# Two-layer streaming encoder step: the start of the weight stream and the sums of squares of the four norms

## The edit

The first weight chunk and the first four x tiles come, and are split, in halves; the x halves are issued by ScalarE's queue. TensorE runs eight ones matmuls into an unused bank at the beginning. GpSimd's sums of squares are gone: ScalarE squares and VectorE adds, for all four norms. In the first norm the squares of all eight pairs are taken after ScalarE's work on group one, added by VectorE in three additions of four tiles each between its subtractions for group two, and summed over the partitions after the second chunk of group two, in eight matmuls. In the other norms each pair is squared and added behind the gain of the same pair.

```diff
+WARM = 8
...
-        squares_dim = [v_bd[:, 0:2, :], v_bd[:, 2:4, :]]
+
+        def x_squares(j):
+            return v_bd[:, 2 * j:2 * j + 2, :] if j < 4 else k_bd[:, 2 * j - 8:2 * j - 6, :]
...
-        START_ORDER = ((0, 0, 2), (1, 2, 6), (2, 6, 8), (3, 8, 8))
-        POOL_PAIRS = 5
+        START_ORDER = ((1, 2, 6), (2, 6, 8), (3, 8, 8))
+        HALF_CW = CW // 2
...
-            for kk in range(CH):
+            sp.dma_start(raw[:, 0, 0:CW // 2], w[0, :, 0:CW // 2]).then_inc(sem("raw_half"), 16)
+            sp.dma_start(raw[:, 0, CW // 2:CW], w[0, :, CW // 2:CW]).then_inc(landed[0], 16)
+            for kk in range(1, CH):
...
-                    if ready is not None:
-                        pe.wait_ge(ready[0], ready[1] + ready[2](kk))
-                    pe.wait_ge(low_ready, n * CH + kk + 1)
+                    halved = n == G_INA and kk == 0
+                    if halved:
+                        pe.wait_ge(x_low_ready, 1)
+                        pe.wait_ge(sem("half_low"), 1)
+                    else:
+                        if ready is not None:
+                            pe.wait_ge(ready[0], ready[1] + ready[2](kk))
+                        pe.wait_ge(low_ready, n * CH + kk + 1)
                     for k2 in range(CK):
+                        if halved and k2 == CK // 2:
+                            pe.wait_ge(x_low_ready, 2)
+                            pe.wait_ge(low_ready, 1)
...
-                pe.wait_ge(sum_ready, POOL_PAIRS + 8 * i)
-                out = ps[:, 6 if i == 0 else 4, 0:T]
+                pe.wait_ge(sum_ready, 1 + 7 * i)
                 if i == 0:
-                    pe.wait_ge(sem("dim_squares"), 1)
-                    for u in range(2):
-                        pe.matmul(out, ones[:, :], squares_dim[1][:, u, :], start=u == 0, stop=False)
-                pe.matmul(out, ones[:, :], acc2[:, 0, :], start=i > 0, stop=False)
+                    for f in range(2):
+                        for u in range(4):
+                            last = pe.matmul(ps[:, 4 + f, T:T + T // 2], ones[:, :],
+                                             v_bd[:, u, T // 2 * f:T // 2 * (f + 1)], start=u == 0, stop=u == 3)
+                    last.then_inc(ss_ready, 1)
+                    return
+                out = ps[:, 4, 0:T]
+                pe.matmul(out, ones[:, :], acc2[:, 0, :], start=True, stop=False)
                 pe.matmul(out, ones[:, :], acc2[:, 1, :], start=False, stop=True).then_inc(ss_ready, 1)
...
-            def pairs(base, count, moving, first_ready=None, apart=False, lead=0, window=None):
-                group(base, base % 2, moving, ready=first_ready, apart=apart, lead=lead, window=window)
-                if apart:
-
-                    pe.wait_ge(mean_ready, 1)
-                group(base + 1, (base + 1) % 2, moving, apart=apart, lead=lead)
+            def pairs(base, count, moving, first_ready=None, apart=False, lead=0, windows=(None, None)):
+                group(base, base % 2, moving, ready=first_ready, apart=apart, lead=lead, window=windows[0])
+                group(base + 1, (base + 1) % 2, moving, apart=apart, lead=lead, window=windows[1])
...
+            for _ in range(WARM):
+                pe.matmul(ps[:, 7, 0:P], ones[:, :], ones[:, :], start=True, stop=True)
+            pairs(G_INA, IN_A, X, x_tiles(0), apart=True, windows=(None, sum_after(0, 1)))
...
+            act.dma_start(resid[:, 0:2, :], ins["x"][:, 0:2, :]).then_inc(sem("x_half"), 16)
             act.dma_start(gains[:, :, :], ins["gains"]).then_inc(sem("gains_landed"), 16)
+            act.dma_start(resid[:, 2:4, :], ins["x"][:, 2:4, :]).then_inc(x_landed[0], 16)
...
+            def square_resid(i, j):
+
+                if j >= 2:
+                    act.wait_ge(sum_ready, 1 + 7 * (i - 1) + j - 1)
+                act.activation(spare if j else acc2, resid[:, 2 * j:2 * j + 2, :], ACT.Square)\
+                   .then_inc(sem("resid_squared"), 1)
...
+                    square_resid(i_norm, j)
...
+            act.wait_ge(sem("raw_half"), 16)
+            act.copy(w_high[:, 0, 0:HALF_CW], raw[:, 0, 0:HALF_CW]).then_inc(sem("half_high"), 1)
+            act.wait_ge(sem("x_half"), 16)
+            gain_high(0, 0)
+            act.wait_ge(landed[0], 16)
+            act.copy(w_high[:, 0, HALF_CW:CW], raw[:, 0, HALF_CW:CW]).then_inc(high_ready, 1)
+            act.wait_ge(x_landed[0], 16)
+            gain_high(0, 1)
...
+            def square_x(j0, j1):
+                for j in range(j0, j1):
+                    act.activation(x_squares(j), resid[:, 2 * j:2 * j + 2, :], ACT.Square).then_inc(sem("x_squared"), 1)
+
+            square_x(0, 4)
             high(1, 0)
+            square_x(4, 6)
             high(1, 1)
+            square_x(6, 8)
+            high(1, 2)
+            high(1, 3)
             norm(0)
             low_copy(0, 0)
-            body(1)
+            high(2, 0)
+            high(2, 1)
             low_copy(1, 1)
...
+            def add_x_squares(i):
+
+                dve.wait_ge(sem("x_squared"), 4 + 2 * i)
+                four, more = v_bd[:, 0:4, :], (v_bd[:, 4:8, :], k_bd[:, 0:4, :], k_bd[:, 4:8, :])[i]
+                ins_ = dve.tensor_tensor(four, four, more, ALU.add)
+                if i == 2:
+                    ins_.then_inc(sum_ready, 1)
+                else:
+                    link(ins_)
+
             def evac_apart(n, odd, out, rows=P, first=False):
 
                 if first:
 
                     low(1, 0)
+                    add_x_squares(0)
+                    low(1, 1)
+                    add_x_squares(1)
+                    add_x_squares(2)
+                    low(1, 2)
+                    low(1, 3)
+                    norm(0)
                     dve.wait_ge(chunk_used, CH)
-                    low(1, 1)
-                    norm(0)
+                elif n == 1:
+                    low(2, 0)
+                    dve.wait_ge(chunk_used, 2 * CH)
+                    low(2, 1)
...
+            def add_squares(i, j):
+
+                if j == 0:
+                    return
+                dve.wait_ge(sem("resid_squared"), 8 * (i - 1) + j + 1)
+                if j >= 2:
+                    dve.wait_ge(sum_ready, 1 + 7 * (i - 1) + j - 1)
+                dve.tensor_tensor(acc2, acc2, spare, ALU.add).then_inc(sum_ready, 1)
...
+                    dve.tensor_scalar(mean_sq.rearrange("p (f t) -> p f t", f=2), ps[:, 4:6, T:T + T // 2], 1.0 / D, EPS,
+                                      ALU.mult, ALU.add).then_inc(mean_ready, 1)
+                else:
+                    dve.tensor_scalar(mean_sq, ps[:, 4, 0:T], 1.0 / D, EPS, ALU.mult, ALU.add).then_inc(mean_ready, 1)
...
+                    add_squares(i_norm, j)
...
+            dve.wait_ge(sem("half_high"), 1)
+            dve.tensor_tensor(w_low[:, 0, 0:HALF_CW], raw[:, 0, 0:HALF_CW], w_high[:, 0, 0:HALF_CW].bitcast(F32),
+                              ALU.subtract).then_inc(sem("half_low"), 1)
+            dve.wait_ge(sem("x_half"), 16)
+            gain_low(0, 0, 1)
+            dve.wait_ge(high_ready, 1)
+            dve.tensor_tensor(w_low[:, 0, HALF_CW:CW], raw[:, 0, HALF_CW:CW], w_high[:, 0, HALF_CW:CW].bitcast(F32),
+                              ALU.subtract).then_inc(low_ready, 1)
+            dve.wait_ge(x_landed[0], 16)
+            gain_low(0, 1, 2)
...
-            for j in range(POOL_PAIRS, 8):
-                r = resid[:, 2 * j:2 * j + 2, :]
-                first = j == POOL_PAIRS
-                link(dve.tensor_tensor(squares_dim[first], r, r, ALU.mult))
-                if not first:
-                    last = dve.tensor_tensor(squares_dim[1], squares_dim[1], squares_dim[0], ALU.add)
-                    if j < 7:
-                        link(last)
-            last.then_inc(sem("dim_squares"), 1)
...
-            def sum_squares(i, first_group=None):
-
-
-                before = POOL_PAIRS + 8 * (i - 1) if i else 0
-                for j in range(8 if i else POOL_PAIRS):
-                    if first_group is not None:
-                        pool.wait_ge(evacuated, first_group + j + 1)
-                    else:
-                        pool.wait_ge(x_landed[j // 2], 16)
-                    r = resid[:, 2 * j:2 * j + 2, :]
-                    if j >= 2:
-                        pool.wait_ge(sum_ready, before + j)
-                    if j == 0:
-                        pool.tensor_tensor(acc2, r, r, ALU.mult).then_inc(sum_ready, 1)
-                    else:
-                        link(pool.tensor_tensor(spare, r, r, ALU.mult))
-                        pool.wait_ge(sum_ready, before + j)
-                        pool.tensor_tensor(acc2, acc2, spare, ALU.add).then_inc(sum_ready, 1)
...
-            sum_squares(0)
...
-            sum_squares(1, G_OUT0 + OUT_G)
-            sum_squares(2, G_MLP0 + E_OUT0 + 3 * QG + 8)
-
+            pool.wait_ge(hid_low_ready, hid_at["B"] + JOBS)
...
-            sum_squares(3, G_OUT1 + E_OUT0 + OUT_G)
```

(32 more changed lines are left out.)

## What the kernel has to compute

```python
def trunk(x, caches_even, caches_odd):
    for i in range(DEPTH):                     # 2 layers
        h = rms_norm(x, attn_norm[i])
        y, st = (even_mixer, odd_mixer)[i % 2](h, ...)   # h @ w_in, attention, @ w_out
        x = x + y
        x = x + squared_relu_mlp(rms_norm(x, mlp_norm[i]), w_up[i], w_down[i])
    return x, new_states

def rms_norm(x, gain):
    y = x * lax.rsqrt(jnp.mean(x * x, axis=-1, keepdims=True) + EPS)
    return y * gain

def squared_relu_mlp(h, w_up, w_down):
    return jnp.square(jax.nn.relu(h @ w_up)) @ w_down
```

## Baseline

| | before |
|---|---|
| median of three runs | 2580.4 us |
| the profiled execution | 2579.63 us, span 2577.7 us |
| TensorE (PE) busy | 2539.3 us, 99%, 19241 matmuls |
| VectorE (DVE) busy | 1426.1 us, 55% |
| ScalarE (ACT) busy | 989.9 us, 38% |
| GpSimd (POOL) busy | 152.5 us, 6% |
| mean granted TensorE clock | 0.998 of full speed |
| TensorE busy from 0 to 12.4 us | 0.00 us |
| TensorE busy from 12.4 to 20.6 us | 4.70 us of 8.20 |
| TensorE busy from 20.6 to 33 us | 12.39 us of 12.40, clock 0.86 |
| TensorE busy from 46 to 100 us | 54.00 us of 54.00, clock 1.00 |

### Its profile

The page is one execution under the profiler, slowest core; times in us unless marked ns, Lnnn a source line. Parts: engine busy times, 40 slices in busy tenths (PEclk is TensorE's granted clock), DMA queues, the critical chain, the costliest instruction groups (busy, mean ns, idle before and its releaser), DMA issues.

```text
span 2577.7 us, 46987 instructions
## 1 busy us (share of the span) xinstructions
PE 2539.3 (99%) x19241; PEld 2497.2 (97%) x19241; DVE 1426.1 (55%) x1628; ACT 989.9 (38%) x1244; POOL 152.5 (6%) x159
## 2 busy tenths in 40 slices
PE   7999999999999999999999999999999999999998
PEld 7989999999999999999999998999999999999998
DVE  6577866654454454455644554666545544544543
ACT  4343544433333333333333444444333333333332
POOL 2002122100000000001300000021000000000000
PEclk9999999999999999999999999999999999999999
DMA  5545554454445445444555546554454455544553
GB/s 204 169 158 178 185 193 166 163 168 166 164 167 168 164 164 169 166 164 163 166 199 166 182 149 214 195 171 164 164 169 166 164 166 166 167 164 168 168 177 129
DMA packets 118706, 439.28 MB, mean 170 GB/s; under 512 B 14418, under 2 KB 14812, under 8 KB 116212
## 3 DMA queue, kind: packets, MB, share of 16 engines
q1 hardware_dynamic: 109440, 398.77, 46.2%
q0 software_dynamic: 6352, 31.26, 3.4%
q10 hardware_dynamic: 2724, 6.46, 0.8%
HBM read 426.17 MB, written 10.19 MB: 169 GB/s over the span
## 4 chain that ended last, share of the span: by engine, by line
PE 95%; DVE 2%; issue 1%; ACT 1%; DMA 0%; POOL 0%; SPq 0%; DVEq 0%; ACTq 0%; POOLq 0%
PE ps L381 28%; PE ps L383 28%; PE ps L382 28%; PE ps L348 3%; PE ps L350 2%; PE ps L349 2%; DVE w_low L1134 1%; PE ps L558 1%; ACT w_high L801 1%; PE ps L510 0%; DMA resid<-in_x 0%; PE ps L559 0%; PE ps L573 0%; PE ps L613 0%; PE ps L456 0%
## 5 line engine op out<-in xcount | busy, mean ns | idle before, releaser
L1134 DVE TENSOR_TENSOR w_low<-raw,w_high 128x1024 fp32r<-128x1024 f32 x756 | 943.2, 1248 | 936.0 <-ACT w_high L801 933.7
L801 ACT CAST w_high<-raw 128x1024 fp32r<-128x1024 f32 x756 | 792.9, 1049 | 1430.9 <-PE ps L383 1337.5
L381 PE MATMUL ps<-x_parts,w_high 128*128 128x288 f32 x3472 | 1036.9, 299 | 22.6 <-DVE x_parts L1208 15.9
L382 PE MATMUL ps<-x_parts,w_high 128*128 128x288 f32 x3472 | 1022.8, 295 | 0.0
L383 PE MATMUL ps<-x_parts,w_low 128*128 128x288 f32 x3472 | 1021.2, 294 | 0.0
L381 PEld LDWEIGHTS ps<-x_parts,w_high 128*128 128x128 f32 x3472 | 651.5, 188 | 31.2 <-issue 20.3
L382 PEld LDWEIGHTS ps<-x_parts,w_high 128*128 128x128 f32 x3472 | 656.7, 189 | 2.1 <-issue 1.9
L383 PEld LDWEIGHTS ps<-x_parts,w_low 128*128 128x128 f32 x3472 | 655.8, 189 | 0.0
L381 PE MATMUL ps<-hid_parts_a,w_high 128*128 128x288 f32 x1024 | 303.1, 296 | 0.0
L383 PE MATMUL ps<-hid_high_b,w_low 128*128 128x288 f32 x1024 | 302.3, 295 | 0.0
L382 PE MATMUL ps<-hid_low_b,w_high 128*128 128x288 f32 x1024 | 302.3, 295 | 0.0
(11 more groups left out here) (334 smaller groups left out, 1801.6 us busy)
## 6 DMA issues: line engine op xcount, KB each, us to landing
raw<-in_w SPq DMA_DIRECT2D x756, 512.0 KB, 3.3
tmp<-norm_rows ACTq DMA_DIRECT2D x6, 576.0 KB, 4.5
resid<-in_x SPq DMA_DIRECT2D x4, 576.0 KB, 7.4
proj<-norm_rows ACTq DMA_DIRECT2D x4, 576.0 KB, 5.1
out_y<-resid POOLq DMA_DIRECT2D x8, 288.0 KB, 2.4
scr<-in_k_past_B POOLq DMA_DIRECT2D x2, 1024.0 KB, 5.5
scr<-in_v_past_B POOLq DMA_DIRECT2D x2, 1024.0 KB, 6.7
scr<-in_k_past_C POOLq DMA_DIRECT2D x2, 1024.0 KB, 7.7
```

What stands on the lines that cost most here:

```text
L381: pe.matmul(out, wh, high, start=k == 0, stop=end and apart)
L382: pe.matmul(out_low, wh, low, start=k == 0 and apart, stop=False)
L801: act.copy(w_high[:, kk % 2, :], raw[:, kk, :]).then_inc(high_ready, 1)
L1134: dve.tensor_tensor(w_low[:, kk % 2, :], raw[:, kk, :], w_high[:, kk % 2, :].bitcast(F32), ALU.subtract)\
```

## Expected

TensorE, busy 99% of the span, was taken to bound the kernel. The start was to give 7.5 us less, the three later norms nothing and the warm-up little: 2573 us, range 2569 to 2577.

## Timing with the edit

The edit hardly moved the run time (-0.36%).

| | before | after |
|---|---|---|
| median, 8 runs each | 2579.94 us | 2570.03 us |
| lowest and highest | 2576.56 to 2583.06 | 2567.83 to 2571.62 |
| span of the profiled execution | 2577.7 us | 2567.6 us |
| VectorE busy | 1426.1 us | 1391.8 us |
| ScalarE busy | 989.9 us | 1008.7 us |

The ratio is 0.9964, with a 95% interval from 0.9956 to 0.9973: 9.9 us less. The forecast was 2573 us.

The account below looks back on a forecast made before the run.

Parts of the forecast that it names:

- ScalarE and VectorE have room, and I count nothing: Three later norms: the added squares and additions fit, as ScalarE is 38% and VectorE 55% busy; no gain or loss counted.
- The start was forecast as 7.5 us: Up to group three of the weights: it would start near 40 us instead of 47.5, 7.5 us less.
- VectorE's products get short: First norm: VectorE's four products of x take 5.50 us beside GpSimd's squares, 1.79 us once GpSimd is done.
- the early first matmul: Start of group one: with halves landed near 4 us, the first matmul comes at 6.5 us instead of 12.48.
- x would land as before: Group one: x tiles for chunk one ready near 11 us, the last but two landed at 11.4 us.
- The queue ahead of group two: ScalarE's seven transfers (about 0.5 us each) and four squares (0.68 us) precede its cast, ending near 23.5; group two starts at 24.7.
- the sum inside it: Group two: the first norm's eight sum matmuls add 0.5 us of work.
- the stall of 1 us forecast for VectorE's additions: Group two: VectorE's additions of 1.5 us and the sum matmuls add about 1 us of stall.
- The halves: Start: half a chunk landed near 4 us, cast and products done to 6.4, first matmul at 6.5, partly at half speed.
- the warm-up: Start: the eight ones matmuls end some 3 us before real work, so little was counted for them.

## Review

### Why the time was forecast nearly, and its terms were not

**The main cause.** The kernel is 9.9 us faster (2579.94 to 2570.03 us) because GpSimd no longer does arithmetic beside VectorE. With only the three later norms taken off GpSimd, and the old start, the kernel took 2571.91 us against 2578.56. With all of the change and GpSimd arithmetic put back at those norms, on data of its own that nobody waits for, it took 2581.12 us. The mechanism: beside a GpSimd product and addition, VectorE's subtraction that makes the low part of a weight chunk takes 1.92 us instead of 1.23 and its two products of x 2.11 instead of 0.94. The slowed subtraction ends 0.06 us before the first matmul that needs its result, at the place where TensorE loses the most (0.19 us), and each of the 24 pairs of output tiles takes about 0.25 us longer (6.61 us instead of 6.37, and 12.97 instead of 12.72), 6 us in all. At the start it is the same: with GpSimd's first loads held back the new kernel took 2567.89 us, and with GpSimd arithmetic of the old size added to that, for nobody, 2575.26. In the run with the arithmetic put back at the later norms the loss is larger, up to 0.7 us a pair, since VectorE then has the additions of the new kernel too, and 1.1 us of its 12.3 us of span are a wait for a load.

The Trainium skill, "SBUF — State Buffer", section "Who interferes with whom", says that a VectorE instruction with two inputs in SBUF and a GpSimd instruction that reads SBUF get in each other's way, as they share a read interface. This case's traces agree: both slowed instructions have such inputs, and ScalarE's gain took 0.96 us at norm four in both kernels.

**"ScalarE and VectorE have room, and I count nothing" for the later norms: this step failed.** It asked whether the new work fits, by busy shares of the whole span (38% and 55%), and it took TensorE, 99% busy, to have little to win behind the start. It does fit: a pair before norm four has its ScalarE square (0.67 us) and VectorE addition (0.75 us) and still lasts the 6.37 us of its matmuls. It did not ask what goes away. The slowing of VectorE by GpSimd was read from the start of the trace (5.50 against 1.79 us for four products) and counted only there. At the later norms two such products stood with 2.11 us in the trace of before, where 0.94 us was measured once GpSimd was silent, and the like instructions stood 6.61 us apart where 48 matmuls take 6.37. The missing term was 5.8 us of span, measured alone as 6.7 us of time.

**The start was forecast as 7.5 us and gave 4.3 us.** The weights come in groups of four chunks, 24 matmuls a chunk; the forecast had group one ended near 22 us, group two started at 24.7 and group three near 40 instead of 47.5. (By its own terms, 24.7 + 12.7 + 1.5, group three would start at 38.9, and the gain would be 8.6 us; and behind the third quarter of x four more tiles were to come, where it speaks of the last but two.) That VectorE's products get short was right (1.80 us for four), and the early first matmul nearly (6.5 us forecast, 7.81 measured). What was wrong is that x would land as before, its third quarter near 11.4 us. It came at 16.53 us, since GpSimd without squares issues 1.5 MB of loads for the first attention from 2.72 us on instead of from 22 us, into the transfers of x and the weights. So the third chunk started at 20.69 us and not at 15.5, and group one ended at 28.6. With those loads held back the quarter came at 11.80 us, group two started at 24.75, as forecast, and the first addition to the residual came 2.3 us earlier; at the end 2567.89 us were measured, which is not clearly apart from 2570.03.

**The queue ahead of group two cost nothing, and the sum inside it more than forecast.** ScalarE's seven small transfers and four squares stand ahead of its cast for group two; forecast was a stop of TensorE until 24.7 us behind a cast ending near 23.5. The cast ran from 25.71 us, but group one itself ended only about 28.6 us, so the delay cost nothing; it cost 1.97 us in the run with the loads held back, where group one ended early. The sum inside group two (16 short matmuls in the trace, 34.98 to 37.10 us) held up the weights by about 1.9 us, against 0.5 us forecast for it; the stall of 1 us forecast for VectorE's additions did not come, as the 48 matmuls of group two ahead of the sum took the 6.35 us that they need (28.63 to 34.98 us).

**The halves and the warm-up.** For the warm-up little was counted, and without it the kernel took 2569.70 us. The halves carried the early start of the forecast, and without them it took 2569.23 us: neither shows a gain in this kernel. An account of the start by the first addition of an attention output to the residual, which stands behind everything of the start, one profile each and so good to about 1.5 us: 345.5 us before; 346.7 with the new start, loads held and GpSimd arithmetic put back; 338.9 without that arithmetic (7.8 earlier); 341.2 with the loads early as in the change (2.3 later). So the start's gain too is GpSimd's silence, and the loads that this silence let loose took part of it back. The old norm sum held TensorE from 31.92 to 34.84 us between the groups, 2.9 us, the new one 1.9; that 1 us is in the new start and was not tested by itself.

**Where the numbers met.** 2573 us was forecast and 2570.03 measured, so near by luck: 3.2 us too many at the start stood against some 6 us left out later; the order of the two parts was the reverse of the forecast.

### What to carry to other kernels

Before leaving arithmetic on GpSimd because it has time, compare the durations of one VectorE instruction with and without GpSimd at work beside it, in every stage where both run, and the distance between two like instructions with the time that their matmuls take: a loss of 0.25 us per group can hide under a TensorE that is shown as 100% busy. When an engine is freed of work, look at what stands next in its queue: its loads start earlier and share the transfer time with those that the critical path needs. An early first matmul was worth nothing here, as a later tile of the same group set the pace.

### What the runs showed of the hardware that was not expected

- VectorE's subtraction beside GpSimd's product of 1.15 us and the start of its addition took 0.7 us longer (1.92 against 1.23), and GpSimd's own addition took 2.29 us there against 1.50 us at the start.
- After stops of about 3 us TensorE's matmuls were still at full pace and slowed only later. In the kernel after TensorE stood for 3.05 us until 20.69 us; its matmuls then followed at full pace until 21.8 us and at half pace (0.24 us apart, 1.2 GHz) until 25.1 us, with a granted clock of 0.69 from 20 to 25 us. After the warm-up matmuls the first real ones at 7.81 us also began at full pace and fell to half at 8.4 us; without the warm-up they were at half pace from the first.
- While the early loads ran beside x and the weights, the loads themselves took long: that of the first attention's values 12.2 us to land instead of 6.5, and those of three quarters of x 13.4 us (median) instead of 7.4 for all four.
